# Two-layer diffusion trunk: the last feed-forward's output product with tokens on partitions

### What is the reference?

```python
def swiglu(h, w_in, w_out):                      # w_in 1024 x 5632, w_out 2816 x 1024
    gte, up = jnp.split(h @ w_in, 2, axis=-1)
    return (jax.nn.silu(gte) * up) @ w_out

def reference(x, c, ctx, ...):
    for l in range(2):
        sh1, sc1, g1, sh2, sc2, g2 = jnp.split((jax.nn.silu(c) @ mod_w[l] + mod_b[l])[:, None, :], 6, axis=-1)
        ...
        x = x + g1 * o
        x = x + g2 * swiglu(modulate(rms_norm(x, norm2_g[l]), sh2, sc2), ffn_w_in[l], ffn_w_out[l])
        ...
    return x
```

### What was edited?

The last feed-forward's output product takes the hidden tiles as the stationary operand (128 tokens) and moves the weights, 512 columns at a time, into four banks (two column halves by two token tiles), which collect over both halves of the hidden tiles. There are six weight blocks in each half instead of eight, of 512 columns by 3 or 4 hidden tiles. `X` before the feed-forward is turned to tokens by TensorE and copied to `x_tok` by ScalarE, one of the four pieces inside the mixer's out projection and three behind the first joint product; the gate is spread to rows and turned behind the first half's input blocks. At the end VectorE multiplies by the gate rows and adds `x_tok`; the turn of the output and the last copy on ScalarE are gone.

```diff
+                if l == 1:
+                    for e in range(2):
+                        for k0, kt in LAST_PARTS[half]:
+                            stream.append(("w", ffn_out[l], t0 + k0, kt, 512 * e, 512))
+                    continue
 ...
+        X_TOK = ((0, 0, p7), (0, 1, p5), (1, 0, p6), (1, 1, p7))
+LAST_PARTS = (((0, 4), (4, 4), (8, 4)), ((0, 4), (4, 3), (7, 3)))
 ... ScalarE, ffn(l, t), behind the input blocks
+                    if l == 1 and half == 0:
+                        for e in range(2):
+                            act.wait_ge(s("g_T"), e + 1)
+                            A(g_row[:, 512 * e:512 * e + 512], OUT_BANK[1][e][:, :], ACT.Copy).then_inc(s("g_row_ready"), 1)
+                    if l == 1:
+                        for q in range(half, 6 - 1 * half):
+                            split(w + q + 2 - half)
+                        w += 6
+                        continue
 ... ScalarE, end
             out_projection(C_OUT, 3, LAT, after_C_in["dve"], 1)
+            def x_tok_copy(i):
+
+                c, e, bank = X_TOK[i]
+                act.wait_ge(s("x_tok_T"), i + 1)
+                A(x_tok[:, c, 512 * e:512 * e + 512], bank[:, :], ACT.Copy).then_inc(s("x_tok_ready"), 1)
+
+            x_tok_copy(0)
             norm(3, LAT, FF[1][1] + 1)
+            for i in range(1, 4):
+                x_tok_copy(i)
             ffn(1, LAT)
-            act.wait_ge(s("oT_done1"), 4 * LT)
-            A(otile[:, 1, 512:1024], OUT_BANK[1][1][:, :], ACT.Copy).then_inc(s("out_ready1"), 1)
 ... VectorE
+            def out_tokens(e, c, done):
+
+                cols = slice(512 * e, 512 * e + 512)
+                if e == c == 0:
+                    dve.wait_ge(s("g_row_ready"), 2)
+                    dve.wait_ge(s("x_tok_ready"), 4)
+                step(V_.tensor_tensor(otile[:, c, cols], OUT_BANK[e][c][:, :], g_row[:, cols], ALU.mult))
+                V_.tensor_tensor(otile[:, c, cols], otile[:, c, cols], x_tok[:, c, cols], ALU.add).then_inc(done, 1)
+
+                    if l == 1 and half == 0:
+                        mod_half(6)
 ... VectorE, ffn(l, t), behind the input blocks
+                    if l == 1:
+                        for q in range(half, 6 - 1 * half):
+                            split(w + q + 2 - half)
+                            if half and q == 3:
+                                dve.wait_ge(block_done, w + 3)
+                                for c in range(LT):
+                                    out_tokens(0, c, s("out_first"))
+                        w += 6
+                        continue
 ... VectorE, end
             ffn(1, LAT)
-            dve.wait_ge(s("oT_done1"), 4 * LT)
-            V_.tensor_copy(otile[:, 0, 512:1024], OUT_BANK[1][0][:, :]).then_inc(s("out_ready0"), 1)
+            dve.wait_ge(s("tokens_done"), 1)
+            out_tokens(1, 0, s("out_ready0"))
+            dve.wait_ge(block_done, FF[1][1] + sum(HALF) + 12)
+            out_tokens(1, 1, s("out_ready1"))
 ... TensorE
-            def out_turn(half):
-
+            def x_turn(i):
+
+                c, e, bank = X_TOK[i]
+                if i == 3:
+                    pe.wait_ge(s("x_tok_ready"), 1)
                 for b in range(4):
 ...
+                    ins = T_(bank[:, b * P:(b + 1) * P], X[:, 4 * e + b, c * P:(c + 1) * P])
+                ins.then_inc(s("x_tok_T"), 1)
+
+            def gate_rows():
+
+                pe.wait_ge(s("mod_ready"), 7)
+                pe.wait_ge(s("x_tok_ready"), 4)
+                for e in range(2):
+                    for b in range(4):
+                        ins = T_(OUT_BANK[1][e][:, b * P:(b + 1) * P],
+                                 mod[:, 1, G2 + 4 * e + b, 0:1].to_broadcast([P, P]))
+                    ins.then_inc(s("g_T"), 1)
+
+            def token_out(w, n, half, hid):
+
+                e, (k0, kt) = n // 3, LAST_PARTS[half][n % 3]
+                pe.wait_ge(s("hid_lo_done"), hid + (k0 + kt + 1) // 2)
+                if half == 0 and n == 3:
+                    pe.wait_ge(s("g_row_ready"), 2)
+                part_ready(w + n, 0)
+                w_h, w_l = split_block(w + n, kt, 512)
+                first, last = half == 0 and n % 3 == 0, half == 1 and n % 3 == 2
+                for c in range(LT):
+                    for j in range(kt):
+                        if c == 0 and j == 2:
+                            part_ready(w + n, 1)
+                        xh, xl = (h[:, k0 + j, c * P:(c + 1) * P] for h in (hid_hi, hid_lo))
+                        o = OUT_BANK[e][c][:, :]
+                        mm(o, xh, w_h[:, j, :], start=(first and j == 0), stop=False)
+                        mm(o, xl, w_h[:, j, :], start=False, stop=False)
+                        ins = mm(o, xh, w_l[:, j, :], start=False, stop=(last and j == kt - 1))
+                    if c == 0 and half == 1 and n == 5:
+                        ins.then_inc(s("tokens_done"), 1)
+                ins.then_inc(block_done, 1)
 ... TensorE, ffn(l, t)
                         mod_T(3 * (l + 1))
+                        if l == 1:
+                            for i in range(1, 4):
+                                x_turn(i)
 ...
+                    if l == 1:
+                        if half == 0:
+                            gate_rows()
+                        for n in range(6):
+                            token_out(w, n, half, hid - nt // 2)
+                        w += 6
+                        continue
 ... TensorE, end
             for n in range(1, 8):
                 out_block(1, n)
+                if n == 6:
+                    x_turn(0)
             ffn(1, LAT)
-            out_turn(1)
```

More of the change, by code:

```diff
@@ L291, in build_trunk @@
         otile = view("otile", [LT, D], r_h)
+        x_tok = view("x_tok", [LT, D], r_misc + 16384)
+        g_row = view("g_row", [D], r_misc + 24576)
         def cst(name, lo=0, hi=None, p0=0, p1=P):
@@ L500, in load_ffn @@
                         continue
+                    if l == 1:
+                        for _ in range(6):
+                            load(r)
+                            r, w = r + 1, w + 1
+                        continue
                     load_loop(r, w, 2, lambda q, it: (
@@ L537, in split @@
                 kt, cols = (8, BC) if it is not None else (stream[r][3], stream[r][5])
-                n = kt * cols
+                n, low = kt * cols, 4 * min(cols, BC)
                 if kind == "hi":
@@ L542, in split @@
                         eng.wait_ge(block_done, at(w - 1, it, 4))
-                    for c0, c1 in ((0, 4 * cols), (4 * cols, n)):
+                    for c0, c1 in ((0, low), (low, n)):
                         nc.scalar.activation(w_hi[:, w % 2, c0:c1], raw[:, r % RAW_SLOTS, c0:c1], ACT.Copy)\
@@ L546, in split @@
                 elif cols == 32:
-                    for part, (c0, c1) in enumerate(((0, 4 * cols), (4 * cols, n))):
+                    for part, (c0, c1) in enumerate(((0, low), (low, n))):
                         eng.wait_ge(hi_split, 2 * w + part + 1)
@@ L551, in split @@
                     for part in parts:
-                        c0, c1 = ((0, 4 * cols), (4 * cols, n))[part]
+                        c0, c1 = ((0, low), (low, n))[part]
                         eng.wait_ge(hi_split, at(2 * w + part + 1, it, 8))
@@ L594, in build_trunk, with ffn_reads @@
         FFN_READS = []
-        def ffn_reads():
+        def ffn_reads(updates):
             res = []
@@ L602, in ffn_reads @@
                 res.append(dict(reads))
-                reads["dve"] += 4
+                reads["dve"] += updates
             FFN_READS.append(res)
-        ffn_reads()
+        ffn_reads(4)
         for kind, _, _ in blocksC:
@@ L612, in build_trunk @@
         reads["dve"] += 4
-        ffn_reads()
+        ffn_reads(0)
         @block.gpsimd
@@ L870, in ffn @@
                                 split(w + q + 2, it)
-                    elif l == 0:
+                    else:
                         out_projection(w, 2, t, FFN_READS[0][3]["dve"], 1)
-                    else:
-                        for q in range(1, 7):
-                            split(w + q + 1)
                     w += 8
@@ L1486, in ffn @@
                     hid += nt // 2
+                    if l == 1:
[7 more added lines that the diff above has]
+                        continue
                     if half == 0:
[L1488 to L1491, removed]
+                        mod_final(3)
                         with dve.Fori(0, 2) as it:
@@ L1499, in ffn @@
                         for q in range(8):
-                            if q and (l == 0 or q < 7):
+                            if q:
                                 split(w + q + 1)
-                            if q == 7 and l == 0:
+                            if q == 7:
                                 dve.wait_ge(s("first_done"), 2)
@@ L1507, in ffn @@
                                 update(l, G2, (q // 2) % 2, 2 * (q // 2), t)
```

(3 more changed lines are left out.)

### What did one profiled run look like?

One profiled execution on the slowest core, in us unless ns is written; L12 is line 12 of the kernel. 1 busy time (PEld: TensorE's weight loads), 2 busy tenths in 40 slices (PEclk: granted clock), 3 DMA queues, 4 the chain that ended last, 5 costly groups with the idle time before them and its releaser, 6 DMA issues.

```text
span 1211.6 us, 18283 instructions
## 1 busy us (share of the span) xinstructions
PE 1168.1 (96%) x7462; PEld 955.0 (79%) x7462; DVE 696.6 (57%) x1174; ACT 499.9 (41%) x755; POOL 8.5 (1%) x16
## 2 busy tenths in 40 slices
PE   4999999999999999999999999999889999999998
PEld 3777775787688888888887668898456798999998
DVE  3499998852643234333333378986669646456544
ACT  4343235751443232222222433465258636554442
POOL 0100000000000000000000000000000000000000
PEclk9999999999999999999999999999999999999999
DMA  9745345025543222433124553433004158546632
GB/s 360 255 144 203 131 176 181 1 76 209 198 145 102 87 78 78 138 104 105 65 76 138 206 181 115 128 112 133 1 1 140 37 181 268 178 144 216 196 115 94
DMA packets 121933, 166.49 MB, mean 137 GB/s; under 512 B 4509, under 2 KB 112391, under 8 KB 117639
## 3 DMA queue, kind: packets, MB, share of 16 engines
q1 hardware_dynamic: 121430, 164.99, 40.5%
q10 hardware_dynamic: 433, 0.51, 0.1%
HBM read 164.44 MB, written 1.05 MB: 137 GB/s over the span
## 4 chain that ended last, share of the span: by engine, by line
PE 77%; DVE 16%; ACT 3%; DMA 2%; issue 2%; SPq 0%; ACTq 0%; POOL 0%; DVEq 0%
PE acc L1914 20%; PE acc L1915 20%; PE acc L1916 20%; DVE Y L1254 6%; DVE w_lo L554 2%; PE acc L1976 2%; PE p L1801 1%; PE pmod L1853 1%; PE acc L1978 1%; PE acc L1977 1%; PE acc L2539 1%; PE acc L1801 1%; PE p L2565 1%; DMA xin<-in_ctx 1%; DVE sm L1337 1%
## 5 line engine op out<-in xcount | busy, mean ns | idle before, releaser
L544 ACT ACTIVATE w_hi<-raw 128x1024 fp32r<-128x1024 f32 (+1 forms) x236 | 221.5, 987 | 435.1 <-PE acc L1916 407.0
L554 DVE TENSOR_TENSOR w_lo<-raw,w_hi 128x1024 fp32r<-128x1024 f32 x234 | 258.9, 1148 | 246.1 <-ACT w_hi L544 245.7
L1914 PE MATMUL acc<-Hhi,w_hi 128*128 128x512 f32 (+1 forms) x976 | 334.5, 343 | 6.7 <-POOL ptap L626 4.7
L1916 PE MATMUL acc<-Hhi,w_lo 128*128 128x512 f32 (+1 forms) x976 | 332.0, 340 | 0.0
L1915 PE MATMUL acc<-Hlo,w_hi 128*128 128x512 f32 (+1 forms) x976 | 332.0, 340 | 0.0
L1914 PEld LDWEIGHTS acc<-Hhi,w_hi 128*128 128x128 f32 x976 | 186.0, 191 | 31.7 <-issue 8.7
L1916 PEld LDWEIGHTS acc<-Hhi,w_lo 128*128 128x128 f32 x976 | 185.9, 190 | 20.4
L1915 PEld LDWEIGHTS acc<-Hlo,w_hi 128*128 128x128 f32 x976 | 186.0, 191 | 19.8
L1914 PE MATMUL acc<-hid_hi,w_hi 128*128 128x512 f32 (+1 forms) x448 | 157.3, 351 | 0.0
L1916 PE MATMUL acc<-hid_hi,w_lo 128*128 128x512 f32 (+1 forms) x448 | 155.9, 348 | 0.0
L1915 PE MATMUL acc<-hid_lo,w_hi 128*128 128x512 f32 (+1 forms) x448 | 155.9, 348 | 0.0
(11 more groups left out here) (356 smaller groups left out, 1379.5 us busy)
## 6 DMA issues: line engine op xcount, KB each, us to landing
raw<-in_mod_w SPq DMA_DIRECT2D x48, 1024.0 KB, 5.2
raw<-in_ffn_w_in SPq DMA_DIRECT2D x44, 1024.0 KB, 5.1
raw<-in_od_w_in SPq DMA_DIRECT2D x15, 1024.0 KB, 5.3
raw<-in_ffn_w_out SPq DMA_DIRECT2D x16, 768.0 KB, 4.2
raw<-in_ev_w_in SPq DMA_DIRECT2D x10, 1024.0 KB, 7.5
raw<-in_ffn_w_out SPq DMA_DIRECT2D x16, 640.0 KB, 3.8
raw<-in_od_w_out SPq DMA_DIRECT2D x8, 1024.0 KB, 5.0
raw<-in_ev_w_out SPq DMA_DIRECT2D x8, 768.0 KB, 6.0
```

What stands on the lines that cost most here:

```text
L544: nc.scalar.activation(w_hi[:, w % 2, c0:c1], raw[:, r % RAW_SLOTS, c0:c1], ACT.Copy)\
L554: nc.vector.tensor_tensor(w_lo[:, w % 2, c0:c1], raw[:, r % RAW_SLOTS, c0:c1], w_hi[:, w % 2, c0:c1].bitcast(F32), ALU.subtract).then_inc( ...
L1914: mm(outs[m], hi[:, j, cols], xh, start=(first and j == 0), stop=False)
L1916: ins = mm(outs[m], lo[:, j, cols], xh, start=False, stop=(last and j == kts - 1))
```

### What were the times without the change?

| what | us |
|---|---|
| median of three runs (1213.27 to 1216.18) | 1214.02 |
| the profiled execution's own time | 1213.39 |
| its span | 1211.6 |
| TensorE matmul busy | 1168.1 (96%) |
| VectorE busy | 696.6 (57%) |
| ScalarE busy | 499.9 (41%) |
| eight output transposes in the second half, from 1197.91 | 1.03 |
| last product of the last output block starts | 1205.85 |
| last copy to `otile` (0.69 us) starts | 1207.80 |
| granted clock, 1040 to 1200 us | 1.00 |

### What did the forecast say?

TensorE was taken to bound the last feed-forward. Losses of 6.3 and 0.5 us against savings of 3.2 and 1.3 us made it 2.3 us longer: 1216.3 us, range 1210.5 to 1220 us.

### What happened to the run time?

The edit hardly moved the run time (+0.28%).

The changed kernel takes 1217.2 us in the median (1214.78 to 1219.17, 20 runs) where the kernel before takes 1213.7 us beside it: a ratio of 1.0028, 95% interval 1.0021 to 1.0034, or 3.5 us longer. The forecast was 1216.3 us. The profiled spans are 1214.7 us after and 1211.6 us before.

The account below looks back on a forecast made before the run.

Parts of the forecast that it names:

- copies in front of ScalarE's first split: Start of the last feed-forward: three copies delay ScalarE's split, TensorE goes on near 1032.6 instead of 1026.26, 6.3 us later.
- The term without a size: TensorE's longer idle stretch: a clock that falls there would add to the loss; no size given.
- The rival for these slow products: Run with 52 added transposes: loads and splits starting together keep products at 0.21 us, time near 1217.2 us; no chance given.
- The saving: Last layer's output projection: 528 products of 256 columns, 63.1 us, become 264 of 512, 59.9 us: 3.2 us less.
- eight gate transposes: Last feed-forward: they come as eight output transposes inside the second half go, cancelling at about 1 us each.
- The end of the kernel: After the last product: multiply, add and one store replace some 2.6 us of update, transposes and copy; about 1.3 us less.
- The term that was wrong but small: Out projection ahead of the last feed-forward: four transposes enter it and cost 0.5 us on the path.
- The way to the other side: Stall mostly hidden: savings of 4.5 us less 0.5 us stand, 1210.0 us; chance of faster by over 0.3%: 0.17.

### Why was the prediction right?

**The main cause: copies in front of ScalarE's first split.** The prediction said that the three copies of the turned residual hold up the split behind them, and with it TensorE, for 6.3 us that are never regained. That is what happened. TensorE waited 6.09 us instead of 0.99 us for the first `f_gate` of the last feed-forward, and with the 1.3 us of the added transposes ahead of the wait it went on 6.42 us later. With these turned pieces and copies alone, and nothing else of the change, the kernel before took 1222.2 us instead of 1213.4 us. With both early waits moved away, the copies on ScalarE and, on VectorE, the small step that turns the gate's sums into the gate (`mod_half`), the changed kernel took 1209.6 us, 0.31% less than the kernel before (ratio 0.9957 to 0.9982).

**Why ScalarE's order counted.** Before the change the split ran while TensorE still worked on the second half of the joint product, and the table load of the loop's head lay in idle time. The copies need transposes that come only behind that product, and an engine that takes its list in order can't pass them. So the copies (1.57 us), one table load (1.28 us), the split (2.00 us), the other load (1.28 us) and the gate (0.60 us) stood in a row while TensorE had nothing to do. The Trainium skill, "ScalarE: Activation LUTs", section "What ACT_TABLE_LOAD costs", gives about 1.28 us for the load and a drain of 1.38 us besides. The trace agrees on the load; the next operation starts 1.29 us after the load does, so such a drain doesn't show here.

**The term without a size: the clock.** The prediction named a falling clock as something that would add to the loss and gave it no microseconds. It was 1.85 us: the granted clock fell to 0.50 in the wait and stayed there for the first four microseconds of work, 20 products where the next four held 35 at 1.00. With 52 more transposes filling that wait the clock stayed at 1.00 and the rest of the kernel was 1.85 us shorter in the trace; the medians are 1214.95 us and 1217.2 us. The rival for these slow products, loads and splits that all start then, falls: they were there in that run as well, at the same DMA share. The Trainium skill, "TensorE: Matmul & The Clock Gate", Part 1, puts it that "the default state is throttled, and activity releases the throttle"; the two levels of the trace, 0.50 and 1.00, agree with the two that it names.

**The saving was there, a little more of it than forecast.** The 256-column products became half as many of 512 columns: two of 256 take 0.24 us, one of 512 takes 0.227 us. The prediction put this at 3.2 us and let eight gate transposes cancel the eight output transposes. Measured, the two halves' output gave 1.18 and 2.59 us, 3.77 us together. Two readings account for most of the difference. The prediction divided 20 us by the 169 products that reach into them, 0.119 us; the starts lie 0.120 us apart, which makes the saving 3.4 us. And the gate transposes hold TensorE for 0.80 us (from 1092.31 to the next product at 1093.11), the output transposes for 1.03 us. The end of the kernel, where a multiply, an add and one store replace an update, four transposes, a copy and two stores, gave 1.49 us where 1.3 us was forecast.

**The term that was wrong but small.** Four transposes inside the out projection ahead were put at 0.5 us on the path. They delayed the norm's chain by 0.50 us (its reciprocal starts at 1008.61 instead of 1008.11), but the norm's next step on ScalarE stands behind the split of a weight block, which waits for that block's load and started 0.09 us later (1009.00 instead of 1008.91), and at the transposes behind the joint product 0.09 us was left. That split starts anywhere from 1008.75 to 1010.00 us in the six traces, so these two show only that the 0.50 us was not paid in full there.

In sum, from the trace: 6.42 and 1.85 and 0.09 us lost, 3.77 and 1.49 us won, 3.1 us longer. The forecast was 2.3 us longer with 6.3 and 0.5 us lost, 3.2 and 1.3 us won; that the sums lie only 0.8 us apart is in part luck. The clock's 1.85 us was missing and the stall was 0.1 us short, but the output saved 0.6 us more, the end 0.2 us more, and the out projection cost 0.4 us less. The way to the other side, a stall that is mostly hidden, would have come to 1210.0 us by the prediction; with both early waits taken out the kernel took 1209.6 us, with larger savings and 1.3 us for the moved transposes, which that sum didn't have.

**What this leaves.** With the copies alone moved away the kernel took 1212.0 us and not the 1210 us that was expected of it. In its trace the gate step on VectorE, also moved ahead by the change, then held up TensorE for 1.92 us, and 15 products ran at the low clock. With this step back in its old place it took 1209.6 us. The wait for VectorE doesn't show in the changed kernel, since the longer one for ScalarE covers it. Whether each execution with the copies alone moved paid for the low clock stays open: they took from 1209.2 to 1213.8 us, and one of 1213.2 us was traced.

### What carries over to other kernels?

When small work is put into an engine's list ahead of what feeds the bottleneck, look up what it waits for: three copies of half a microsecond cost 6.4 us here because they wait for work that lies behind the product which used to hide the next split. Price the idle clock of TensorE too, 1.85 us on top of this wait. Once the longest early wait is removed, read the trace again for a second one that it had covered.

### What did the runs show that was not expected?

With the copies alone moved away, a wait of only 1.92 us on TensorE was followed by a half-speed stretch, from near 1029.9 to 1033.3 us, that began when TensorE had been at work again since 1028.27 us: the products start 0.12 us apart up to 1029.8 us and 0.21 us apart within it. Waits of 0.98 and 0.99 us at the same place left the clock at 1.00. In the changed kernel's wait of 6.09 us it fell near 1030.2 us, with TensorE still idle, and stayed down until 1037 us. So the clock of a stretch didn't follow here from that stretch's own work alone; what lies ahead of it has to be read too.
